# A hybrid decoder layer on eight cores: mixer A's Ln of denominators later, zero-padded queries, and cache copies as 2 KB rows with none at the changes of jobs

### What is the reference?

```python
def banded_attention(q, k, v, slopes, sinks, max_delta, dist):
    ...
    s = jnp.einsum("nbqgrd,nbkgd->nbgrqk", qb, kk).astype(jnp.float32) * (hd ** -0.5)
    ...
    p, lse = masked_softmax(s + bias, valid[:, None, None], sink)
    o = jnp.einsum("nbgrqk,nbkgd->nbqgrd", p.astype(v.dtype), vv)

def decode_attention(q, cache_kv, k_new, v_new, n_keys, dil, slopes, sinks, window):
    ...
    keep = min(window, buf_len + t_new)
    new_kv = jnp.stack([kk[:, -keep:], vv[:, -keep:]], axis=2)     # the old cache, one row further
    return o, lse.reshape(n, t_new, n_heads), new_kv

def merge_branches(x, o_a_groups, lse_a, o_b, gates, w_branch_a, w_branch_b, w_out):
    z_a, z_b, g_a, g_b = gates
    wts = jax.nn.softmax(lse_a, axis=0)
    o_a = jnp.einsum("gnth,gnthd->nthd", wts.astype(o_a_groups.dtype), o_a_groups)
    a = o_a.reshape(n, t, A_WIDTH) * jax.nn.silu(z_a)
    b = o_b.reshape(n, t, B_WIDTH) * jax.nn.silu(z_b)
    mixed = jax.nn.sigmoid(g_a) * jnp.einsum("nte,ed->ntd", a, w_branch_a) \
        + jax.nn.sigmoid(g_b) * jnp.einsum("nte,ed->ntd", b, w_branch_b)
    return x + jnp.einsum("ntd,de->nte", mixed, w_out)
```

### Which lines change?

- Each window's two Ln of mixer A's denominators are a step of their own ("finl"), taken three ScalarE steps after the window's last tile instead of right behind it.
- Queries are kept in two planes, one for each head, with zeros in the other head's 64 partitions. The score products take all 128 partitions of the keys and of the plane. The queries with stride 1 are written by two instructions of VectorE instead of one, the others by two copies of GpSimd instead of one.
- The cache copies are cut into rows of 2 KB instead of 15 or 16 long pieces, and the first 18 units of each of mixer A's jobs but the first, and the last 6 of each, issue none. The number of copies is the same, so they lie closer elsewhere.
- Three small buffers move into a region that grows from 32 to 42 KB, with waits that keep them apart from what lies there.

```diff
--- before.py
+++ after.py
@@ -316,18 +316,17 @@
     NL = tiles("nl", 3, [128, 512], F32)
     TT = tiles("tt", 4, [128, 512], F32)
     LD = tiles("ld", 2, [128, 512], F32)
-    BKF = sb("bkf", [128, 512], F32)
-    BKO = sb("bko", [128, 128], F32)
-    BVO = sb("bvo", [128, 128], F32)
 
     RW = Region("rw", NWB * 2048)
     WB = RW.many(NWB, [128, 8, 128], BF16)
-    RA = Region("ra", 32 * 1024)
+    RA = Region("ra", 42 * 1024)
     xTh = RA.carve([128, 8, SBT], BF16)
     RA.reset()
     O3 = RA.many(2, [128, SBT], F32)
-    q3T = RA.carve([128, SBT], BF16)
-    QR = RA.many(6, [128, 512], BF16)
+    q3T = RA.carve([128, 2, SBT], BF16)
+    QRA = RA.carve([128, 12, 512], BF16)
+    QRF, q3F = QRA.bitcast(F32), q3T.bitcast(F32)
+    QR = [QRA[:, 2 * i:2 * i + 2, :] for i in range(6)]
     SZ = RA.many(3, [128, 512], BF16)
     AS = RA.many(3, [128, 512], BF16)
     RB = Region("rb", 24 * 1024)
@@ -354,6 +353,7 @@
     WG += [RW.carve([128, 8, 128], BF16) for _ in range(2)]
     MIX = RD.many(2, [128, 8, 512], BF16)
     CT = RA.many(4, [128, 1024], F32)
+    BKF, BKO, BVO = CT[1][:, 0:512], CT[1][:, 512:640], CT[1][:, 640:768]
     TMP = RD.many(2, [128, 512], F32)
     SGS = RW.carve([128, 16, NS], F32)
     SC = RW.many(3, [128, 16], F32)
@@ -388,7 +388,7 @@
     s_tta, s_mx1, s_mixd, s_outd, s_sdve = sem("tta"), sem("mx1"), sem("mixd"), sem("outd"), sem("sdve")
     s_skp, s_sred, s_sbia, s_spb, s_svp = sem("skp"), sem("sred"), sem("sbia"), sem("spb"), sem("svp")
 
-    s_qre, s_ones, s_ldm, s_asm, s_as0 = sem("qre"), sem("vones"), sem("ldm"), sem("asm"), sem("as0")
+    s_qre, s_qr0, s_qzero, s_q3zero, s_ones, s_ldm, s_asm, s_as0 = sem("qre"), sem("qr0"), sem("qzero"), sem("q3zero"), sem("vones"), sem("ldm"), sem("asm"), sem("as0")
 
     d_wb, d_xst, d_xt, d_scrx = sems("dwb", NWB), sems("dxst", 4), sems("dxt", 4), sems("dscrx", 4)
     d_as, d_ko, d_vo, d_ab, d_xr, d_xro, d_ct = sems("das", 3), sems("dko", 3), sems("dvo", 7), sems("dab", 2), sems("dxr", 4), sems("dxro", 4), sems("dct", 4)
@@ -407,9 +407,8 @@
             r = 1
             while r < L:
                 nr = min(256, L - r)
-                o = 16 if nr % 16 == 0 else (15 if nr % 15 == 0 else 1)
-                RCOPY.append((ca_d[g][n, r:r + nr, :].rearrange("(o i) c -> o (i c)", o=o),
-                              sa_d[g][n, r - 1:r - 1 + nr, :].rearrange("(o i) c -> o (i c)", o=o)))
+                RCOPY.append((ca_d[g][n, r:r + nr, :].rearrange("r (h c) -> h r c", h=2),
+                              sa_d[g][n, r - 1:r - 1 + nr, :].rearrange("r (h c) -> h r c", h=2)))
                 r += nr
     RCOPY.append((cb_d[:, 1:128, :].rearrange("n r c -> n (r c)"), sb_d[:, 0:127, :].rearrange("n r c -> n (r c)")))
 
@@ -614,6 +613,7 @@
         s3 = base % 2 if c == 0 else (s3 + 1) % 2
         sl = lambda n, base=base: (base + n) % 4
         z = sl(0)
+        job_at = len(M)
         M.append(load_halo(K3S[s3], K3S[s3].ap, (scr_kh[2][c], keptk[2][c])))
         M.append(load_halo(V3S[s3], V3S[s3].ap, (scr_vh[2][c], keptv[2][c])))
         M.append(load_halo(K2S[z], K2S[z].ap, (scr_kh[1][c], keptk[1][c])))
@@ -632,7 +632,7 @@
                                  kout=(pa_d[2], 512 * w, 4, 128 * c) if last else None))
 
             def q3_unit(w):
-                q3v = q3T.rearrange("p (r i) -> p r i", r=16)[:, :, 32 * w:32 * w + 32]
+                q3v = q3T.rearrange("p h (r i) -> p h r i", r=16)[:, :, :, 32 * w:32 * w + 32]
                 u = job(norm_unit((k, CH_Q(3, c)), xfill[w], "x", 4, qdst=q3v, step=16, q_tile=q3_tile))
                 q3_units.append(u)
                 return u
@@ -648,8 +648,8 @@
                 v2 = pa_d[1][:, 512 + 128 * c:640 + 128 * c].rearrange("(i r) c -> r i c", r=4)
                 us.append(v_unit((k, CH_V(2, c)), [xfill[w]], "x", [(512 * w + r, 4) for r in range(4)], [("pair", V2S[cu], 0)], [V2S[cu]], 4,
                                  vout=[v2[i] for i in range(4)] if tail else None))
-                uq1 = norm_unit((k, CH_Q(1, c)), xfill[w], "x", 0, [(ALL, QR[q1])], q_tile=qr_tile[q1])
-                uq2 = norm_unit((k, CH_Q(2, c)), xfill[w], "x", 2, qdst=QR[q2].rearrange("p (r i) -> p r i", r=4), step=4, q_tile=qr_tile[q2])
+                uq1 = norm_unit((k, CH_Q(1, c)), xfill[w], "x", 0, [(H0, QR[q1][H0, 0, :]), (H1, QR[q1][H1, 1, :])], q_tile=qr_tile[q1])
+                uq2 = norm_unit((k, CH_Q(2, c)), xfill[w], "x", 2, qdst=QR[q2].rearrange("p h (r i) -> p h r i", r=4), step=4, q_tile=qr_tile[q2])
                 uz = silu_unit((k, CH_ZA(c)), xfill[w], zi, sz_fin[zi])
                 uz.need = sz_fin[zi].t_last if sz_fin[zi] is not None else -1
                 us += [uq1, uq2, uz]
@@ -681,7 +681,7 @@
             after = len(M) + 1
             for r0 in range(0, 16, 4):
                 for h in (0, 1):
-                    dil_tiles(after, c, h, 16, kc3, r0, kp3, r0, vc3, r0, vp3, r0, q3_units, q3T, r0,
+                    dil_tiles(after, c, h, 16, kc3, r0, kp3, r0, vc3, r0, vp3, r0, q3_units, q3T[:, h, :], r0,
                               lambda r: (lambda ps: ps[:, 128 * (r % 4):128 * (r % 4) + 128]), True, Fin("ev3", h, c, r0=r0))
             q3_tile = len(A) - 1
             if s == 0:
@@ -707,8 +707,8 @@
                 fins = [Fin("A", h, c, gw, w, zi=zi, sz=us[-1]) for h in (0, 1)]
                 fins[1].other, fins[0].mate = fins[0], fins[1]
                 for h in (0, 1):
-                    band_tiles(after, c, h, K1S[cu], V1S[cu], K1S[pv_], V1S[pv_], [us[-3]], QR[q1], True)
-                    dil_tiles(after, c, h, 4, K2S[cu], 0, K2S[pv_], 0, V2S[cu], 0, V2S[pv_], 0, [us[-2]], QR[q2], 0,
+                    band_tiles(after, c, h, K1S[cu], V1S[cu], K1S[pv_], V1S[pv_], [us[-3]], QR[q1][:, h, :], True)
+                    dil_tiles(after, c, h, 4, K2S[cu], 0, K2S[pv_], 0, V2S[cu], 0, V2S[pv_], 0, [us[-2]], QR[q2][:, h, :], 0,
                               lambda r: (lambda ps: strided(ps, r, 4, 128)), False, fins[h])
                 qr_tile[q1] = qr_tile[q2] = fins[1].t_last = len(A) - 1
                 sz_fin[zi] = fins[1]
@@ -723,6 +723,11 @@
                             side.append(parts[i + 2][1])
                 else:
                     M.append(xload(nxt))
+        if c:
+            for u in [v for v in M[job_at:] if v.copyw][:18]:
+                u.copyw = 0
+        for u in [v for v in M if v.copyw][-6:]:
+            u.copyw = 0
     last_a = len(A) - 1
     k = "b"
     base = ring[0]
@@ -746,7 +751,7 @@
                             vout=[pb_d[:, 128:256] if i == 3 else None for i in range(4)] if tail else None)))
         for c in range(4):
             qi, zi = next_qr(), next_sz()
-            uq = job(norm_unit((k, CH_BQ(c)), xfill[w], "x", 6, [(ALL, QR[qi])], q_tile=qr_tile[qi]))
+            uq = job(norm_unit((k, CH_BQ(c)), xfill[w], "x", 6, [(H0, QR[qi][H0, 0, :]), (H1, QR[qi][H1, 1, :])], q_tile=qr_tile[qi]))
             M.append(uq)
             uz = job(silu_unit((k, CH_ZB(c)), xfill[w], zi, sz_fin[zi]))
             uz.need = sz_fin[zi].t_last
@@ -756,7 +761,7 @@
             fins[1].other, fins[0].mate = fins[0], fins[1]
             for h in (0, 1):
                 kv = c // 2
-                band_tiles(after, c, h, ks[kv], vs[kv], kps[kv], vps[kv], [uq], QR[qi], True, fins[h])
+                band_tiles(after, c, h, ks[kv], vs[kv], kps[kv], vps[kv], [uq], QR[qi][:, h, :], True, fins[h])
             qr_tile[qi] = fins[1].t_last = len(A) - 1
             sz_fin[zi] = fins[1]
         if gw == 0:
@@ -919,34 +924,46 @@
     def has_act(what, u):
         if what == "post":
             return u.kind in ("norm", "silu") or (u.kind == "v" and u.vout is not None)
-        return what in ("score", "kout") or (what == "fin" and (u.kind != "A" or u.h == 1))
+        return what in ("score", "kout") or (what == "fin" and u.kind != "A")
 
     def spread(steps):
 
         out, due = [], []
-
-        def advance():
-            what, u = due.pop(0)
+        after = {"silu2": "silu3", "finl": "finx"}
+
+        def advance(i):
+            what, u, k = due.pop(i)
             out.append((what, u, 0))
-            if what == "silu2":
-                due.append(("silu3", u))
+            if what in after:
+                due.append([after[what], u, 1])
 
         for step in steps:
             what, u, n = step
-            if (what == "mm" and n == 5) or (what == "post" and u.kind not in ("norm", "silu")) or what in ("kout", "piece", "send"):
+            if what in ("piece", "send") or (what == "post" and u.kind in ("fload", "abl", "sstart", "merge")):
                 while due:
-                    advance()
+                    advance(0)
+            elif (what == "mm" and n == 5) or (what == "post" and u.kind not in ("norm", "silu")) or what == "kout":
+                while any(d[0] not in ("finl", "finx") for d in due):
+                    advance(next(i for i, d in enumerate(due) if d[0] not in ("finl", "finx")))
```

(48 more changed lines are left out.)

### Where does the old version spend its time?

The page is one execution under the profiler, slowest core; times in us unless marked ns, Lnnn a source line. Parts: engine busy times, 40 slices in busy tenths (PEclk is TensorE's granted clock), DMA queues, the critical chain, the costliest instruction groups (busy, mean ns, idle before and its releaser), DMA issues.

```text
span 2243.2 us, 44235 instructions; the slowest of 8 cores (2224.5 to 2243.2 us)
## 1 busy us (share of the span) xinstructions
PE 1866.2 (83%) x14352; PEld 1059.9 (47%) x14352; DVE 1232.4 (55%) x1948; ACT 1187.6 (53%) x2190; POOL 432.6 (19%) x513
## 2 busy tenths in 40 slices
PE   3677676888899968988869898884887899999996
PEld 1454453554555536555445554442443445444443
DVE  3544355545455534555525556673774677667763
ACT  3544365667476745767637685785887111111110
POOL 1132102113112221121311212331223011111111
PEclk8798887999899988999979998897998999999998
DMA  7597766789857895659866688797455577666765
GB/s 177 146 219 202 143 160 136 150 171 184 183 163 154 177 200 140 172 144 207 160 151 172 167 173 188 155 167 161 141 169 135 162 212 226 203 211 200 198 181 150
DMA packets 133134, 387.66 MB, mean 173 GB/s; under 512 B 15392, under 2 KB 87600, under 8 KB 128656
## 3 DMA queue, kind: packets, MB, share of 16 engines
q10 hardware_dynamic: 5680, 178.06, 32.8%
q1 hardware_dynamic: 97024, 119.95, 19.8%
q0 software_dynamic: 30208, 86.82, 17.7%
HBM read 360.08 MB, written 230.06 MB: 263 GB/s over the span
## 4 chain that ended last, share of the span: by engine, by line
PE 60%; ACT 11%; issue 9%; DVE 8%; DMA 8%; ACTq 1%; another core or an unknown queue 1%; POOL 0%; DVEq 0%; SPq 0%; POOLq 0%
PE ps L1141 19%; PE ps L1252 9%; PE ps L1138 8%; PE ps L1199 6%; PE ps L1179 5%; PE ps L1271 5%; PE ps L1284 4%; PE ps L1152 2%; DMA rw<-win 2%; DMA sa<-ra 2%; ACT nl L1385 2%; DVE pt L1575 2%; DMA xT<-scr_x 2%; ACT expt L1404 2%; ACT sq L1357 1%
## 5 line engine op out<-in xcount | busy, mean ns | idle before, releaser
L1141 PE MATMUL ps<-xT,rw 128*128 128x512 bf16 x2368 | 629.3, 401 | 52.5 <-DMA xT<-scr_x 34.4
L1575 DVE TENSOR_TENSOR pt<-expt,mask 128x512 bf16<-128x512 f32 x512 | 379.1, 756 | 228.8 <-ACT expt L1404 207.7
L1141 PEld LDWEIGHTS ps<-xT,rw 128*128 128x128 bf16 x2368 | 235.7, 104 | 291.4 <-issue 100.0
L1404 ACT ACTIVATE expt<-ps 128x512 f32<-128x512 f32 x512 | 298.8, 602 | 94.2 <-PE ps L1179 87.0
L1357 ACT ACTIVATE sq<-ps 128x512 bf16<-128x512 f32 x257 | 151.4, 589 | 222.1 <-PE ps L1141 221.2
L1385 ACT ACTIVATE nl<-ps,epsS 128x512 f32<-128x512 f32 x257 | 175.8, 684 | 150.0 <-PE ps L1152 143.0
L1138 PE MATMUL ps<-rw,xT 128*128 128x128 bf16 x3328 | 224.0, 226 | 12.4 <-issue 11.0
L1138 PEld LDWEIGHTS ps<-rw,xT 128*128 128x128 bf16 x3328 | 212.7, 121 | 20.7 <-issue 14.5
L1199 PE MATMUL ps<-pt,rd 128*128 128x128 bf16 (+1 forms) x1280 | 186.7, 277 | 12.4 <-DVE pt L1575 6.5
L1792 POOL COPY ra<-sq 128x512 bf16<-128x512 bf16 x64 | 67.1, 1048 | 650.2 <-DVE sq L1535 575.7
L1179 PE MATMUL ps<-ra,rd 64*128 64x128 bf16 (+1 forms) x1280 | 157.1, 237 | 38.5 <-DVE ra L1614 25.8
(11 more groups left out here) (172 smaller groups left out, 2500.2 us busy)
## 6 DMA issues: line engine op xcount, KB each, us to landing
xT<-scr_x SPq DMA_DIRECT2D x40, 1024.0 KB, 10.5
sa<-ca ACTq DMA_DIRECT2D x32, 1020.0 KB, 8.9
ra<-ca POOLq DMA_DIRECT2D x48, 512.0 KB, 6.4
rw<-win POOLq DMA_DIRECT2D x72, 256.0 KB, 13.9
rb<-x SPq DMA_DIRECT2D x32, 512.0 KB, 6.1
rb<-xh SPq DMA_DIRECT2D x16, 512.0 KB, 7.5
scr_x<-xT POOLq DMA_DIRECT2D x8, 1024.0 KB, 9.3
scr_ab<-ra SPq DMA_DIRECT2D x64, 128.0 KB, 5.3
```

Source lines behind the costliest of these rows:

```text
L1141: ins = pe.matmul(bank[:, 0:u.ncols], lhsT=wt[:, n, :], rhs=rhs, start=(n == 0), stop=(n == 7))
L1404: act.activation(out=EXPT[u.t % 3][:, :], in_=PS[3 + u.st][:, :], func=AF.Exp, scale=0.125).then_inc(s_exp, 1)
L1575: dve.tensor_tensor(out=PT[u.t % 4][:, :].rearrange("p (a c) -> p a c", c=256), in0=EXPT[u.t % 3][:, :].rearrange("p (a c) -> p a c", c=25 ...
```

### How fast was the old version?

| | before |
|---|---|
| time, median of 3 runs | 2269.33 us (2262.44 to 2276.88) |
| time of the profiled execution | 2244.81 us |
| its span on the slowest core | 2243.2 us |
| TensorE busy | 1866.2 us, 83% |
| VectorE busy | 1232.4 us, 55% |
| ScalarE busy | 1187.6 us, 53% |
| GpSimd busy | 432.6 us, 19% |
| mean granted TensorE clock, core 3 | 0.923 |
| chain that ended last | TensorE 60%, ScalarE 11%, issue 9%, VectorE 8%, DMA 8% |

### Faster or slower?

The edit cost 89.3% of the run time.

The changed kernel takes 4294.86 us (median of 3 runs, 4292.35 to 4303.63) against 2269.33 us: a ratio of 1.893, interval 1.883 to 1.904. It lies far outside the range given.

A forecast was written before the change was run, and what follows sets the result against it. It took TensorE with what feeds it, busy for 83% of the span, to bound the kernel. The terms -20 -8 -5 -15 +12 summed to -36 us, giving 2233 us, range 2180 to 2290.

The forecast's parts named there:

- the copies' queue keep its share of the DMA engines near 33%: Cache copies' DMA queue: 2 KB rows would keep the share near 33%, from 32.8%, and let loads pass between them.
- The strongest way to the other side: Cache copies: 2 KB rows at 0.2 us raise the share to 48%, ScalarE held, 2310 us; slower by over 1%: 0.18.
- No copies at the changes of jobs: Mixer A's job changes: 20 us of 33.3 idle taken back, 5 us by the clock, 8 us in Mixer B.
- Ln later: ScalarE's 58.0 us idle before the 32 first Ln goes away; a quarter counted, -15 us.
- Zero planes: Score products stay 226 ns; VectorE's 64 more evictions cost 48 us, a quarter showing, +12 us; GpSimd's copies taken as 0.

### Why was the prediction wrong?

The main cause. The new layout of the cache copies has an outer dimension of 2, and each copy ran on 2 of the 16 DMA engines. A copy of 1 MB then needs 256 packets x 84.5 ns = 21.6 us, all 176 together 3.63 ms. ScalarE, which issues them among its own work, is held in the issue, a median of 15.6 us for each copy where it was 0.52 us, 2560 us in all where it was 91. The other engines wait for ScalarE's Exp (VectorE for 1775 us, before 208), TensorE falls from 83% busy to 49%, and its clock, granted at 0.92 before, averages 0.70 to 0.73. With this layout alone on the kernel before, the time was 4194 us; with all of the change but this layout, 2212 us.

Two things are in this loss, and no run takes them apart with two engines, as none lets another engine issue the copies. The copies alone, from 0.22 ms on, would have kept the kernel to about 3.85 ms (estimated from the packets). The hold of ScalarE comes on top. That it costs time by itself is seen with the copies spread over four engines: their queue was at work for 2117 us, and the kernel took 2679 us.

The Trainium skill, page "DMA: Bandwidth & Descriptors", section "Why a DMA increments its semaphore by 16 and not by 1", states the rule: a DMA runs on the largest number up to 16 that divides the slowest dimension of both its patterns. The traces agree where that dimension is 2, 4 or 16: by their records of completion the copies used 2, 4 and 16 engines, with 2.0, 3.6 and 9.4 packets in flight and 15.6, 4.6 and 0.60 us of issue. One case of the runs must be known beside it: the long copies of before, written with an outer dimension of 15 or 1 but contiguous, ran on 16 engines all the same.

Step by step:

- The forecast had the copies' queue keep its share of the DMA engines near 33%, with loads passing between the rows. This is the step that failed. It summed packets as if they were spread over 16 engines. The size of a packet was priced, the engine that it goes to was not, though the diff shows it: "(o i) c -> o (i c)" with o of 16 or 15 became "r (h c) -> h r c" with h of 2. The price was near: a row was taken at 0.13 us, and it took 0.085 us on two engines and 0.148 us over sixteen, where the queue's share was 36.2%. On two engines the share fell to 10.7% of a span nearly twice as long, because the other 14 engines did nothing for this queue. The packets of before, read as 31 KB and 2.07 us each, were a mean: half of the 5680 records are of 4 bytes, and the data went in pieces of up to 64 KB, 4.12 us each. The rate per byte is not touched by it.
- The strongest way to the other side named the right engine, ScalarE held while it issues, with 2310 us. Its price came from a share of all 16 engines, as if the rows cost 0.2 us each; the cause is not the cost of a row. With the same rows over sixteen pieces the kernel took 2229 us, and the hold was nearly gone, 197 us in all.
- No copies at the changes of jobs, forecast at -25 us there and -8 us in Mixer B. Alone it changed nothing (ratio 1.0014, 0.9986 to 1.0042). The stalls were indeed the copies': the halo's loads land in 10 us instead of 28, and TensorE, counted by its instructions, is 30 us ahead of the kernel before at 1300 us. But the same copies lie closer elsewhere. In Mixer B, where 8 us were to be saved, the small stores land later and TensorE's wait behind the store of rows grew instead, on one core from 25.8 to 31.4 us. By 1800 us the lead was gone; part of its loss was not traced to a wait. The forecast counted the place that was relieved and not the one that was loaded.
- Ln later, forecast at -15 us: it brought 1.1%, about 25 us, a good two fifths of the 58.0 us of idle time before the Ln, of which 1.3 us were left. A quarter was counted.
- Zero planes, forecast at +12 us: about -0.9%, near -20 us, by comparison across two chips. VectorE did get its extra evictions, and the forecast's 48 us for them stand (64 more of 750 ns), but the product's own duration was the wrong thing to read. TensorE's busy time fell by 98.4 us. With 64 rows, the product behind a group of score products started 149 ns after its last one, and with 128 rows 56 ns; into a group it was 310 and 215 ns, and there are 504 groups. The Trainium skill, page "TensorEngine Tiling (Array Packing)", section "Key Properties", says that a change of the tiling mode drains the engine. The traces agree in so far as each change between 64 and 128 rows costs near 0.095 us; what the engine does in that time they do not show.
- The rest of the change summed to 0.981 of the kernel before, about 42 us, close to the 36 us forecast. That is luck: one term was nothing, one was too small and one had the wrong sign.

What stays open: how much backlog the queue takes before it holds its issuer; how the 2026 us divide between the copies' own time and the hold of ScalarE; why some 2 KB copies over 15 or 16 engines still held ScalarE for up to 8.4 us, where long pieces never held it for over 1 us; and whether 2 KB rows over 16 engines differ from 64 KB pieces (0.990 against 0.981, overlapping intervals, 16 short copies still on two engines).

### What carries over to other kernels?

When a diff rewrites the pattern of a DMA, read the outer dimension first: its bytes and packets say what it costs if spread, and with rows of 2 KB the outer dimension said over how many engines it was spread. Work out what the busiest engine has to carry, here 3.63 ms. Then ask which engine issues it, because a backlogged queue stops that engine's computing too; here 0.52 us of issue became 15.6. And a copy moved out of a crowded stretch is a copy moved into another: add up both places, small stores included.

### What did the runs show of the hardware?

- A queue's share of DMA time can fall (32.8% to 10.7%) while the queue becomes the bottleneck, if its packets sit on few engines. Packets in flight while the queue works, 12.1 before and 2.0 after, say it where the share does not.
- DRAM-to-DRAM packets of 2 KB took 84.5 ns with two engines in use by their queue (24.2 GB/s for one engine) and 148.1 ns on average with sixteen (13.8 GB/s). Pieces of 64 KB over sixteen took 4.36 us on average before, 15.0 GB/s for one engine.
- An engine that issues a copy can be held in the issue: for a median of 15.6, 4.6 and 0.60 us with copies of 2 KB rows over 2, 4 and 16 engines, and never over 1 us with long pieces.
- A change between 64-row and 128-row products cost near 0.095 us (149 ns to the next product instead of 56), though each product's own time (226 and 224 ns) showed nothing of it.
